# One transfer for a block's four key tiles, and a ring of five instead of six accumulators

## The chip, the cores and the metric

The kernel runs on the 8 cores of one Trainium2 chip. Every core runs the same program on its own part of the data, and no core waits for another. The time is device microseconds of the slowest core.

## The reference

One inference step of a one-layer streaming encoder. The prompt has 4 sequences of 8192 tokens, width 1024:

```python
proj = rmsnorm(x, norm_mix_g) @ w_in        # c_q 384, c_kv 256, k_rope 32, rg_x 512, rg_gate 512
c_kv, k_rope = rmsnorm(c_kv_raw, kv_norm_g), rope(k_rope_raw, pos)
...
s = q_lat . c_kv + q_rope . k_rope          # 8 heads, block-causal mask (chunks of 64), softmax, times c_kv
...
o_rg = h * gelu(rg_gate)                    # h_t = a_t h_{t-1} + u_t, a and u from gates on a causal conv
x = x + concat([o_mla, o_rg]) @ w_out
up = rmsnorm(x, norm_ffn_g) @ w_ffn_up      # 1024 -> 2 x 2816
upc = causal_dwconv(up, width 3)
x = x + (gelu(upc[..., :2816]) * upc[..., 2816:]) @ w_ffn_down
```

Beside the prompt there are 32 short samples of 16 tokens with caches of 2048 tokens; a core takes four of them. The outputs are the normalised rows, the caches and the recurrent states.

## The kernel before

**Data.** Two cores share a sequence of 8192 tokens. Both compute keys, values and the recurrence for all 16 blocks of 512 tokens (b = 0 to 15); each computes queries, attention, output projection and feed-forward only for its own eight blocks (k = 0 to 7, block b = 2k + 1). Attention of block k runs over 8 heads and k + 1 chunks of 1024 keys, so it grows with k.

**Keys and values of a block** (functions named K...). TensorE transposes the compressed latents (L1105, L1112), multiplies them with the key weights into four PSUM tiles `kn` (L1121, one for each pair of heads, p = 0 to 3) and with the value weights into four tiles (L1129). A key tile is copied to SBUF as bf16: even tiles by ScalarE into `KP[0]` (L847), odd ones by VectorE into `KP[1]` (L990). SyncE stores each with a DMA of its own to `kn_s` in DRAM (L801), 128 KB. A copy into a `KP` buffer first waits until the store of two tiles before, which read that buffer, has landed. The values go through `VX` to `vs_s` in one store of 520 KB for a block (L806), queued on SyncE behind the four key stores.

**Attention** (functions A_...). SyncE loads `KX` (64 rows of `kn_s` for one head, 1024 tokens, L1633, and 64 rows of rotary keys, L1636) and `VS` (L1642), three buffers each. The `KX` load waits for the stores of the head's own key tile in the chunk's two blocks. TensorE computes scores (L1654, L1655), ScalarE the exponentials (L1665), TensorE the products with the values (L1722).

**Recurrence** (R_...): weights `WR` are loaded for each block (L1365, L1368), multiplied at L1569 and L1594, gates at L1579 and L1584.

**Feed-forward** (F_, T_, G_, H_). Weights `WF` stream through five buffers (L1795); 22 pairs of up-projection tiles (L1948), in groups of 4, 4, 4, 4, 3 and 3: first the group's first halves, then its second halves. ScalarE moves a first half from PSUM into an accumulator of the ring `ACA` (L2003), VectorE adds the two further taps (L2030, L2035), ScalarE applies the gelu in place (L2053), and VectorE multiplies the two halves into `HT` (L2065), which frees the accumulator. Second halves use `ACB`, two buffers, filled by VectorE at L2023 for k = 0 to 6 and by ScalarE at L2003 for k = 7. Two `ACA` buffers are also scratch space of a norm (`NF`). The down-projection is L1967, the output projection L1927.

**Casts.** From 98 us to about 460 us of the span GpSimd issues DMAs that convert the f32 weights to bf16 copies in DRAM (L699), at most four under way.

**What sets the order.** Each function is a thread of steps for one engine. A planner (functions `forward`, `backward`, `plan`) plays all threads with a table of durations, picks at each engine the ready step with the most urgent priority, and works out new priorities from the end backwards over some rounds. The result is one fixed order of instructions for each engine; at run time each engine executes in that order and waits at semaphores. Each PSUM bank is given by the planner, too. So an edit in one thread can move instructions anywhere.

Of the kernel before, what the change touches and what calls it, by code (L numbers as in the profile page):

```python
# [7 lines left out]
BF16 = mybir.dt.bfloat16  # L8
# [17 lines left out]
NEGB = -30000.0  # L26
NPAIR = 22
ND = 80
NACA = 6
CAST0, CASTD, CASTN = 80, 4.2, 4  # L30
GROUPS = [range(0, 4), range(4, 8), range(8, 12), range(12, 16), range(16, 19), range(19, 22)]
UPL = [(j, s) for g in GROUPS for s in range(2) for j in g]
# [387 lines left out]
def build_program():  # L420
# [58 lines left out]
    kn_s = dscr("kn_s", [512, SEQ])  # L479
# [4 lines left out]
    def sb(name, shape, dt):  # L484
        return es.enter_context(nc.sbuf_tensor(name, list(shape), dt))
# [29 lines left out]
    KRB = sb("KRB", [128, 4, 128], BF16)  # L515
    KTC = sb("KTC", [128, 2, 512], BF16)
    KTRR = sb("KTRR", [128, 512], BF16)
    KP = [sb("KP%d" % i, [128, 512], BF16) for i in range(2)]
    VX = sb("VX", [128, 8, 4, 65], BF16)
    PTH = sb("PTH", [128, 512], BF16)  # L520
    T1 = PTH[:].bitcast(F32)[:, 0:128].rearrange("p (a b) -> p a b", a=4)
# [19 lines left out]
    OT = sb("OT", [128, 4, 512], BF16)  # L541
    ACA = [sb("ACA%d" % i, [128, 512], F32) for i in range(NACA)]
    ACB = [sb("ACB%d" % i, [128, 512], F32) for i in range(2)]
# [11 lines left out]
    PS = [PSA[:, i * 512:(i + 1) * 512] for i in range(8)]  # L555
    PSP = [PSA[:, i * 512:(i + 2) * 512] for i in range(7)]
    PSB = [PS[i].bitcast(BF16) for i in range(8)]
    banks = Banks()
    sigs = []

    def sig(name, slots=0):
# [17 lines left out]
        sig("L_" + n, s) for n, s in (("xd", 1), ("tabd", 1), ("dc", 1), ("dr", 1), ("hst", 1), ("hrd", 1),  # L579
                                      ("sfc", 1), ("xf", 7))]  # L580
    W_ckv, W_pkr, W_krs, W_kn, W_vs = [sig("W_" + n, s) for n, s in
                                       (("ckv", 2), ("pkr", 1), ("krs", 1), ("kn", 2), ("vs", 1))]
    W_xm, W_y, W_out, W_yd = sig("W_xm", 3), sig("W_y", 4), sig("W_out", 7), sig("W_yd", 8)

    C_dve, C_pool, C_act = sig("C_dve"), sig("C_pool"), sig("C_act")
# [1 line left out]
    K_act, K_pool, K_dve, K_pe = [sig("K_" + n) for n in ("act", "pool", "dve", "pe")]  # L587
# [17 lines left out]
    def at_p(b, f):  # L605
        return (b + f - 2.0) / 2.0
# [169 lines left out]
    def K_sp(q):  # L776
        for b in range(NBLK):
            own = b // 2 if b % 2 else None
            if b:
                q.wait_ge(*K_pool.at("krb", b - 1))  # L780
            q.e.dma_start(out=TABK[:], in_=tabk_d[b]).then_inc(*L_tabk.mark(b))
            yield at_p(b, 0.0) - 0.2
            if own is not None:
                for s in range(4):
                    t = 4 * b + s
                    q.wait_ge(*K_dve.at("ckv", t))
                    q.e.dma_start(out=pckv_d[own * 512 + s * 128:own * 512 + (s + 1) * 128, :],
                                  in_=CKV[t % 2][:]).then_inc(*W_ckv.mark(t))
                    yield at_p(b, 0.1 + 0.1 * s)
                q.wait_ge(*K_pool.at("kr", b))  # L790
                q.e.dma_start(out=pkr_d[own * 512:(own + 1) * 512, :].rearrange("(s p) e -> p s e", p=128),
                              in_=KR[:, :, :]).then_inc(*W_pkr.mark(b))
                yield at_p(b, 0.5)
            cs = slice(b * 512, (b + 1) * 512)
            q.wait_ge(*K_dve.at("ktr", b))
            q.e.dma_start(out=kr2_s[:, cs], in_=KTRR[64:128, :]).then_inc(*W_krs.mark(b))
            yield at_p(b, 0.5)
            for p in range(4):
                n = 4 * b + p
                q.wait_ge(*(K_dve if n % 2 else K_act).at("kp", n))  # L800
                q.e.dma_start(out=kn_s[p * 128:(p + 1) * 128, cs], in_=KP[n % 2][:]).then_inc(*W_kn.mark(n))  # L801
                yield at_p(b, 0.55 + 0.03 * p)
            if b == 1:
                q.wait_ge(*K_pool.at("one"))
            q.wait_ge(*K_act.at("vx", 4 * b + 3))
            q.e.dma_start(out=vs_s[:, :, 4 * b:4 * b + 4, :].rearrange("h p s d -> p h (s d)"),  # L806
                          in_=VX[:].rearrange("p h s d -> p h (s d)")).then_inc(*W_vs.mark(b))
            yield at_p(b, 0.9)
        q.wait_ge(*K_pool.at("krb", NBLK - 1))
        q.e.dma_start(out=TABK[:64, 0, :], in_=tabs_d).then_inc(*L_tabk.mark(NBLK))  # L810
        yield DEC
        q.wait_ge(*K_dve.at("ckv", NTILE))
        q.e.dma_start(out=sckv_d, in_=CKV[0][:64, :]).then_inc(*W_ckv.mark(NTILE))
        yield DEC
        q.wait_ge(*K_pool.at("kr", NBLK))
        q.e.dma_start(out=skr_d, in_=KR[:64, 0, :]).then_inc(*W_pkr.mark(NBLK))
        yield DEC
        for g in range(16):
            if g == 0:
                q.wait_ge(*W_pkr.at(NBLK))  # L820
                q.wait_ge(*K_pool.at("krb", NBLK))
            else:
                q.wait_ge(*K_pool.at("krc", g - 1))
            q.e.dma_start(out=KR[:], in_=ckr_d[g]).then_inc(*L_dr.mark(g))
            yield DEC + 0.02 + 0.005 * g
        q.wait_ge(*W_ckv.at(NTILE))
        yield 9.0
# [13 lines left out]

    def Kp_scalar(q):
        for m in range(0, 4 * NBLK, 2):
            if m >= 2:
                q.wait_ge(*W_kn.at(m - 2))
            q.wait_ge(*K_pe.at("kn", m))
            q.e.copy(out=KP[0][:], in_=PS[banks.of("kn", m)]).then_inc(*K_act.mark("kp", m))  # L847
            yield at_p(m // 4, 0.55 + 0.03 * (m % 4))

    def Kv_scalar(q):  # L850
# [133 lines left out]

    def Kp_vec(q):
        for m in range(1, 4 * NBLK, 2):
            if m >= 2:
                q.wait_ge(*W_kn.at(m - 2))
            q.wait_ge(*K_pe.at("kn", m))
            q.e.tensor_copy(out=KP[1][:], in_=PS[banks.of("kn", m)]).then_inc(*K_dve.mark("kp", m))  # L990
            yield at_p(m // 4, 0.55 + 0.03 * (m % 4))

    def Kv_vec(q):
# [631 lines left out]
    def A_sp(q):  # L1625
        for i, (k, h, c) in enumerate(ACH):
            p = h // 2
            if i >= 3:
                k3, h3, c3 = ACH[i - 3]
                q.wait_ge(*A_qk.at("s", k3, h3, 4 * c3 + 3))  # L1630
            q.wait_ge(*W_kn.at(8 * c + p))
            q.wait_ge(*W_kn.at(8 * c + 4 + p))
            q.e.dma_start(out=KX[i % 3][0:64, :], in_=kn_s[h * 64:(h + 1) * 64, c * 1024:(c + 1) * 1024]  # L1633
                          ).then_inc(*L_kn.mark(i))
            q.wait_ge(*W_krs.at(2 * c + 1))
            q.e.dma_start(out=KX[i % 3][64:128, :], in_=kr2_s[:, c * 1024:(c + 1) * 1024]).then_inc(*L_kr.mark(i))  # L1636
            yield a_prio(k, h, 4 * c - 4)
            if i >= 3:
                q.wait_ge(*A_av.at("v", k3, h3, 4 * c3 + 3))
            q.wait_ge(*W_vs.at(2 * c))  # L1640
            q.wait_ge(*W_vs.at(2 * c + 1))
            q.e.dma_start(out=VS[i % 3][:], in_=vs_s[h, :, c * 8:c * 8 + 8, :]).then_inc(*L_vs.mark(i))  # L1642
            yield a_prio(k, h, 4 * c - 4)
# [108 lines left out]
    XYY = XN2T[:].rearrange("p a s -> p (a s)").bitcast(F32).rearrange("p (a n) -> p a n", a=2)  # L1752
    NF = [XNF[:], ACA[NACA - 2][:].bitcast(BF16), ACA[NACA - 1][:].bitcast(BF16)]

# [226 lines left out]
    def ac_of(k, j, isb):  # L1981
        m = NPAIR * k + j
        return ACB[m % 2] if isb else ACA[m % NACA]

# [503 lines left out]
    for eng, names in order.items():  # L2488
        q = Eng(engines[eng])
# [177 lines left out]
```

## Time and profile before

| | us |
|---|---|
| median of 3 runs | 2720.36 (2719.21 to 2728.41) |
| the profiled execution | 2720.36 |
| its span, core 3 | 2719.2 |
| spans of the 8 cores | 2672.2 to 2719.2 |
| TensorE busy | 2447.9 (90%) |
| ScalarE busy | 2057.4 (76%) |
| VectorE busy | 1789.5 (66%) |

The profiled execution has the median's time, and 1.2 us of it lie outside the span. The shares are means over stages that differ: the first 480 us and the last 70 us are unlike the middle.

### The profile page before, as it was taken

The numbers are of one execution on the slowest core, as the hardware profiler recorded it, in microseconds if no ns is written. First come the engines' busy times: TensorE is split into PE (matmuls) and PEld (weight loads), VectorE is DVE, ScalarE is ACT, GpSimd is POOL, SyncE is SP. The second block draws the span as 40 slices with busy tenths as digits, with TensorE's granted clock in tenths as the row PEclk, the third lists the DMA queues.
The fourth block names the chain that finished last, engine by engine and source line by source line (L and its number), as shares of the span: only waits on it lengthen the run. The fifth ranks groups of instructions, "written<-read, shape, count | busy, mean of one in ns | idle before, by whom it ended". The sixth has DMA issues, their size and how long they took to land.

```text
span 2719.2 us, 69985 instructions; the slowest of 8 cores (2672.2 to 2719.2 us)
## 1 busy us (share of the span) xinstructions
PE 2447.9 (90%) x22440; PEld 1521.2 (56%) x22440; DVE 1789.5 (66%) x3269; ACT 2057.4 (76%) x2922; POOL 468.9 (17%) x1187
## 2 busy tenths in 40 slices
PE   4667888999999999999999999999998899998897
PEld 2233544475566556755576556765565655575645
DVE  4567797948966886678647665478633467547484
ACT  3376787647877987799878999789997888768552
POOL 4434332110112101201103001130100111012100
PEclk8778899999999999999999999999999999999998
DMA  9799999566557655775548555584455766577654
GB/s 191 140 151 158 197 173 195 159 188 183 156 154 214 182 155 148 193 199 155 162 130 242 143 160 149 134 249 140 144 150 109 232 149 152 145 208 234 187 153 137
DMA packets 291897, 462.39 MB, mean 170 GB/s; under 512 B 39772, under 2 KB 125596, under 8 KB 291544
## 3 DMA queue, kind: packets, MB, share of 16 engines
q1 hardware_dynamic: 268616, 428.98, 57.4%
q0 software_dynamic: 22928, 28.94, 8.4%
q8 instruction: 193, 3.16, 0.5%
q14 instruction: 160, 1.31, 0.2%
HBM read 438.22 MB, written 70.00 MB: 187 GB/s over the span
## 4 chain that ended last, share of the span: by engine, by line
PE 65%; DMA 11%; issue 7%; ACT 6%; DVE 5%; SPq 4%; POOL 2%; DVEq 0%; ACTq 0%; POOLq 0%
PE PSA L1948 17%; PE PSA L1967 11%; PE PSA L1722 7%; PE PSA L1654 7%; PE PSA L1655 7%; PE PSA L1927 3%; PE PSA L1569 3%; ACT PT L1665 2%; DMA WF<-wout_s 2%; DMA kn_s<-KP 1%; DMA W_UQX<-w_uqx 1%; PE PSA L1594 1%; PE PSA L1085 1%; PE PSA L1295 1%; PE PSA L1313 1%
## 5 line engine op out<-in xcount | busy, mean ns | idle before, releaser
L1665 ACT ACTIVATE PT<-PSA 128x1024 bf16<-128x1024 f32 (+2 forms) x1152 | 1110.9, 1000 | 247.7 <-PE PSA L1655 220.7
L1948 PE MATMUL PSA<-XN2T,WF 128*128 128x512 bf16 x2816 | 686.0, 383 | 21.4 <-DVE ACB L2035 8.7
L1722 PEld LDWEIGHTS PSA<-VS,PT 128*128 128x128 bf16 x8832 | 417.2, 98 | 230.0 <-issue 39.0
L1654 PE MATMUL PSA<-QT,KX 128*128 128x512 bf16 (+1 forms) x1152 | 435.3, 378 | 55.1 <-ACT PT L1665 45.2
L1722 PE MATMUL PSA<-VS,PT 128*128 128x65 bf16 x8832 | 458.6, 194 | 14.6 <-DMA VS<-vs_s 7.5
L1655 PE MATMUL PSA<-QT,KX 128*128 128x512 bf16 (+2 forms) x1152 | 428.3, 372 | 0.2 <-issue 0.2
L1948 PEld LDWEIGHTS PSA<-XN2T,WF 128*128 128x128 bf16 x2816 | 258.4, 98 | 303.4 <-issue 53.1
L1967 PE MATMUL PSA<-WF,HT 128*128 128x256 bf16 x2816 | 343.4, 274 | 12.6 <-DMA WF<-wdn_s 8.2
L1967 PEld LDWEIGHTS PSA<-WF,HT 128*128 128x128 bf16 x2816 | 269.3, 98 | 65.5 <-issue 15.5
L1654 PEld LDWEIGHTS PSA<-QT,KX 128*128 128x128 bf16 x1152 | 113.1, 98 | 129.5 <-issue 91.7
L2030 DVE SCALAR_TENSOR_TENSOR ACA<-PSA,CST,ACA 128x511 f32<-128x511 f32 x176 | 131.1, 745 | 78.3 <-ACT ACA L2003 71.8
L2003 ACT ACTIVATE ACA<-PSA,CST 128x512 f32<-128x512 f32 x176 | 138.3, 792 | 50.2 <-PE PSA L1948 48.8
L1498 DVE SCALAR_TENSOR_TENSOR XC<-RX,CST,XC 128x512 f32<-128x512 f32 (+1 forms) x204 | 147.1, 721 | 9.6 <-DVE XC L1492 0.5
L2023 DVE TENSOR_SCALAR ACB<-PSA,CST 128x512 f32<-128x512 f32 x154 | 123.8, 804 | 38.0 <-PE PSA L1948 37.2
L1569 PE MATMUL PSA<-XNT,WR 128*128 128x512 bf16 x512 | 134.0, 397 | 7.2 <-DMA WR<-wrgx_s 5.9
L2035 DVE SCALAR_TENSOR_TENSOR ACB<-PSA,CST,ACB 128x510 f32<-128x510 f32 x176 | 131.1, 745 | 10.9 <-DVE ACB L2030 0.5
L2035 DVE SCALAR_TENSOR_TENSOR ACA<-PSA,CST,ACA 128x510 f32<-128x510 f32 x176 | 131.0, 744 | 10.1
L1655 PEld LDWEIGHTS PSA<-QT,KX 128*128 128x128 bf16 x1152 | 113.6, 99 | 40.8 <-issue 3.1
L2030 DVE SCALAR_TENSOR_TENSOR ACB<-PSA,CST,ACB 128x511 f32<-128x511 f32 x176 | 131.1, 745 | 5.7 <-issue 0.3
L2065 DVE TENSOR_TENSOR HT<-ACA,ACB 128x512 bf16<-128x512 f32 x176 | 120.6, 685 | 5.0
L1665 ACT ACT_TABLE_LOAD x85 | 109.1, 1283 | 12.7 <-PE PSA L1655 7.2
L2053 ACT ACTIVATE ACA<-ACA 128x512 f32<-128x512 f32 x176 | 96.8, 618 | 20.9 <-DVE ACA L2042 20.4
(304 smaller groups left out, 3526.3 us busy)
## 6 DMA issues: line engine op xcount, KB each, us to landing
WF<-wup_s SPq DMA_DIRECT2D x352, 256.0 KB, 3.0
WF<-wdn_s SPq DMA_DIRECT2D x160, 256.0 KB, 3.4
VS<-vs_s SPq DMA_DIRECT2D x288, 130.0 KB, 3.3
KX<-kn_s SPq DMA_DIRECT2D x288, 128.0 KB, 3.4
KX<-kr_s SPq DMA_DIRECT2D x288, 128.0 KB, 3.7
XT<-xp SPq DMA_DIRECT2D x64, 512.0 KB, 6.3
WR<-wrgx_s SPq DMA_DIRECT2D x68, 256.0 KB, 6.4
WF<-wout_s SPq DMA_DIRECT2D x64, 256.0 KB, 9.5
```

What stands on the lines that cost most here:

```text
L1498: q.e.scalar_tensor_tensor(out=x, in0=r_x(c, b)[:, :, j:j + L], scalar=w[:, j:j + 1], in1=x, op0=ALU.mult, op1=ALU.add).then_inc(*R_dve.ma ...
L1569: i = q.e.matmul(PS[p][:, 0:N], WR[w % 3][:, k, :], xs[:, k, :], start=k == 0, stop=k == 7)
L1654: q.e.matmul(PSP[p][:, 0:n0], KX[i % 3][:, tt * 128:(tt + 1) * 128], QT[:, h, l0:512], start=True, stop=True)
L1655: q.e.matmul(PSP[p][:, n0:n0 + n1], KX[i % 3][:, (tt + 1) * 128:(tt + 2) * 128], QT[:, h, l1:512], start=True, stop=True).then_inc(*A_qk.m ...
L1665: q.e.activation(out=PT[m % 3][:, 0:n0 + n1], in_=PSP[banks.of("s", k, h, u)][:, 0:n0 + n1], func=AF.Exp, scale=SCALE).then_inc(*A_act.mar ...
L1722: i_ = q.e.matmul(PS[a][:, s * 65:s * 65 + 65], PT[m % 3][:, o_:o_ + 128], VS[i % 3][:, 2 * u % 8 + x, :], start=(u, x, s) == (0, 0, 0), s ...
L1948: i = q.e.matmul(PS[p], WF[w % 5][:, c * 128:(c + 1) * 128], XN2T[:, c, :], start=c == 0, stop=c == 7)
L1967: i = q.e.matmul(PS[p][:, s % 2 * 256:s % 2 * 256 + 256], HT[:, j, s * 128:(s + 1) * 128], WF[w % 5][:, j % 4 * 256:j % 4 * 256 + 256], st ...
L2003: i = q.e.activation(out=ac_of(k, j, isb)[:], in_=PS[p], func=AF.Identity, scale=CST[:, C_FCW + ch * 3 + 2:C_FCW + ch * 3 + 3], bias=CST[: ...
L2023: i = q.e.tensor_scalar(out=ac[:], in0=PS[p], scalar1=CST[:, C_FCW + ch * 3 + 2:C_FCW + ch * 3 + 3], scalar2=CST[:, C_FCB + ch:C_FCB + ch ...
L2030: q.e.scalar_tensor_tensor(out=ac[:, 1:512], in0=PS[p][:, 0:511], scalar=CST[:, C_FCW + ch * 3 + 1:C_FCW + ch * 3 + 2], in1=ac[:, 1:512], ...
L2035: q.e.scalar_tensor_tensor(out=ac[:, 2:512], in0=PS[p][:, 0:510], scalar=CST[:, C_FCW + ch * 3:C_FCW + ch * 3 + 1], in1=ac[:, 2:512], op0= ...
```

## The change

A block's key tiles get a buffer each, `KP` becomes one tensor of four tiles (4 KB instead of 2 KB a partition), and one DMA of 512 KB stores all four once the last is copied. A copy now waits only for the store of the block before (from b = 1 on), and a `KX` load waits for the whole block's store. The ring `ACA` has five buffers instead of six (2 KB less a partition), so the ScalarE step of pair m waits for the `HT` product of pair m - 5 instead of m - 6.

```diff
-NACA = 6
+NACA = 5
...
-    KP = [sb("KP%d" % i, [128, 512], BF16) for i in range(2)]
+    KP = sb("KP", [128, 4, 512], BF16)
...
-            for p in range(4):
-                n = 4 * b + p
-                q.wait_ge(*(K_dve if n % 2 else K_act).at("kp", n))
-                q.e.dma_start(out=kn_s[p * 128:(p + 1) * 128, cs], in_=KP[n % 2][:]).then_inc(*W_kn.mark(n))
-                yield at_p(b, 0.55 + 0.03 * p)
+            q.wait_ge(*K_act.at("kp", 4 * b + 2))
+            q.wait_ge(*K_dve.at("kp", 4 * b + 3))
+            q.e.dma_start(out=kn_s[:, cs].rearrange("(w p) t -> p w t", p=128), in_=KP[:, :, :]).then_inc(*W_kn.mark(b))
+            yield at_p(b, 0.6)
...
         for m in range(0, 4 * NBLK, 2):
-            if m >= 2:
-                q.wait_ge(*W_kn.at(m - 2))
+            if m >= 4:
+                q.wait_ge(*W_kn.at(m // 4 - 1))
             q.wait_ge(*K_pe.at("kn", m))
-            q.e.copy(out=KP[0][:], in_=PS[banks.of("kn", m)]).then_inc(*K_act.mark("kp", m))
+            q.e.copy(out=KP[:, m % 4, :], in_=PS[banks.of("kn", m)]).then_inc(*K_act.mark("kp", m))
...
-            q.wait_ge(*W_kn.at(8 * c + p))
-            q.wait_ge(*W_kn.at(8 * c + 4 + p))
+            q.wait_ge(*W_kn.at(2 * c))
+            q.wait_ge(*W_kn.at(2 * c + 1))
```

The VectorE copy is changed in the same way as the ScalarE copy. No matmul, activation or vector instruction is added or taken away; SyncE issues 1980 DMAs instead of 2028. From the key store on, line numbers of the changed kernel are smaller by one.

The planner lays out everything anew. On SyncE, around the stores of block 1 (`KX0` is the first load of attention k = 0), before:

```order
L796 DMA kr2_s<-KTRR 64x512
L801 DMA kn_s<-KP0 128x512
L801 DMA kn_s<-KP1 128x512
L1368 DMA WR1<-wrgg_s 128x1024
L1633 DMA KX0<-kn_s 64x1024
L1636 DMA KX0<-kr2_s 64x1024
L1795 DMA WF1<-wout_s 128x1024
L801 DMA kn_s<-KP0 128x512
L1365 DMA WR2<-wrgx_s 128x1024
L1795 DMA WF2<-wout_s 128x1024
L801 DMA kn_s<-KP1 128x512
L806 DMA vs_s<-VX 128x8x260
```

and after:

```order
L796 DMA kr2_s<-KTRR 64x512
L1794 DMA WF1<-wout_s 128x1024
L1364 DMA WR2<-wrgx_s 128x1024
L1794 DMA WF2<-wout_s 128x1024
L800 DMA kn_s<-KP 128x4x512
L1794 DMA WF3<-wout_s 128x1024
L1794 DMA WF4<-wout_s 128x1024
L805 DMA vs_s<-VX 128x8x260
L781 DMA TABK<-tabk 128x128
L1632 DMA KX0<-kn_s 64x1024
```

The first `KX` load stood between the key stores and now stands behind the key store and the value store.

On SyncE, around the stores of block 3 (the `KX0` load here is the first of attention k = 1 that reads this block), before:

```order
L796 DMA kr2_s<-KTRR 64x512
L801 DMA kn_s<-KP0 128x512
L801 DMA kn_s<-KP1 128x512
L1633 DMA KX0<-kn_s 64x1024
L1636 DMA KX0<-kr2_s 64x1024
L801 DMA kn_s<-KP0 128x512
L801 DMA kn_s<-KP1 128x512
L709 DMA XT1<-xp 128x1024
L806 DMA vs_s<-VX 128x8x260
```

and after:

```order
L796 DMA kr2_s<-KTRR 64x512
L800 DMA kn_s<-KP 128x4x512
L1632 DMA KX0<-kn_s 64x1024
L1635 DMA KX0<-kr2_s 64x1024
L805 DMA vs_s<-VX 128x8x260
L781 DMA TABK<-tabk 128x128
```

Here the `KX` load still stands directly behind the store that it waits for, and the value store behind it.

On TensorE, behind the key matmuls of block 1, before:

```order
L1121 MATMUL PSA<-KTC,W_UKP 128x512 x4
L1129 MATMUL PSA<-W_UV,KTC 128x512 x8
L1304 MATMUL PSA<-IDB,CQN 128x128 x3
L1569 MATMUL PSA<-XNT,WR2 128x512 x4
L1313 MATMUL PSA<-CQNT,W_UQX 128x512 x3
L1569 MATMUL PSA<-XNT,WR2 128x512 x4
L1313 MATMUL PSA<-CQNT,W_UQX 128x512 x21
L1654 MATMUL PSA<-QT,KX0 128x512
```

and after, ahead of the first scores:

```order
L1303 MATMUL PSA<-IDB,CQN 128x128 x3
L1312 MATMUL PSA<-CQNT,W_UQX 128x512 x24
L1578 MATMUL PSA<-XCB,W_RGA 128x512
L1583 MATMUL PSA<-XCB,W_RGI 128x512
L1150 MATMUL PSA<-CKVB,PTH 128x257 x4
L1578 MATMUL PSA<-XCB,W_RGA 128x512
L1583 MATMUL PSA<-XCB,W_RGI 128x512
L1593 MATMUL PSA<-XNT,WR0 128x512 x8
L1593 MATMUL PSA<-XNT,WR1 128x512 x8
L1568 MATMUL PSA<-XNT,WR2 128x512 x8
L1653 MATMUL PSA<-QT,KX0 128x512
```

The first scores have moved behind 24 matmuls of the recurrence (L1593, L1568). Over the run as a whole the stages keep their order: the blocks of keys, attention and feed-forward begin at nearly the same shares of TensorE's work, and behind the last attention the orders are alike.

## Rows read from the trace of the kernel before

**Rows 1.** The page: span, then busy time and share of each engine

```profile
span 2719.2 us, 69985 instructions; the slowest of 8 cores (2672.2 to 2719.2 us)
PE 2447.9 (90%) x22440; PEld 1521.2 (56%) x22440; DVE 1789.5 (66%) x3269; ACT 2057.4 (76%) x2922; POOL 468.9 (17%) x1187
```

**Rows 2.** Stretches: length; busy PE, PEld, DVE, ACT, POOL; granted clock, DMA share, GB/s

```profile
104.00:140.00 36.00, 23.14 (x106) 10.75 (x107) 22.58 (x39) 13.49 (x24) 12.77 (x33) 0.74 0.77 122
140.00:276.00 136.00, 96.15 (x690) 50.71 (x689) 93.40 (x181) 92.27 (x151) 51.80 (x117) 0.84 0.98 157
276.00:480.00 204.00, 172.64 (x1299) 96.55 (x1296) 167.26 (x286) 155.83 (x228) 66.10 (x150) 0.95 0.98 190
480.00:2652.00 2172.00, 2060.82 (x19673) 1298.67 (x19671) 1427.27 (x2629) 1745.23 (x2417) 287.41 (x764) 0.99 0.61 170
```

**Rows 3.** Tile KP: its store; idle before its copies; who waited; store to landing

```profile
L801 SPq DMA_DIRECT2D kn_s<-KP x64: 319/326/1613, 52.3 to 2027.3; - x64
...
  DMA kn_s<-KP: 43.7, 10
...
  PE PSA L1313: 8.2, 2
  PE PSA L1584: 5.1, 1
  PE PSA L1129: 1.6, 1
  PE PSA L1927: 0.9, 1
...
DMA to landing us min/median/max: 1.7/6.9/19.3
```

**Rows 4.** Timeline of SyncE's queue at block 1: start, us, line, DMA

```profile
114.47 1.28 SPq L801 DMA_DIRECT2D kn_s<-KP  x2
...
126.14 0.48 SPq L1633 DMA_DIRECT2D KX<-kn_s  x1
...
127.94 0.38 SPq L801 DMA_DIRECT2D kn_s<-KP  x1
...
131.51 0.38 SPq L806 DMA_DIRECT2D vs_s<-VX  x1
...
150.94 0.32 SPq L1642 DMA_DIRECT2D VS<-vs_s  x1
```

**Rows 5.** Timeline of ScalarE and TensorE behind block 1

```profile
126.20 0.59 ACT L847 CAST KP<-PSA 128x512 bf16<-128x512 f32 x1 [7.20 <-DMA kn_s<-KP]
126.93 1.44 PE L1313 MATMUL PSA<-CQNT,W_UQX 128*128 128x512 bf16 x3 [6.77 <-ACT KP L847]
...
159.52 0.71 PE L1722 MATMUL PSA<-VS,PT 128*128 128x65 bf16 x10 [5.46 <-DMA VS<-vs_s]
```

**Rows 6.** The stretch behind that stall, columns as in rows 2

```profile
127.00:137.00 10.00, 9.85 (x34) 3.86 (x33) 6.37 (x11) 2.21 (x6) 2.57 (x7) 0.71 0.81 152
```

**Rows 7.** SyncE's queue at block 3

```profile
258.58 0.52 SPq L801 DMA_DIRECT2D kn_s<-KP  x1
...
267.95 0.45 SPq L1633 DMA_DIRECT2D KX<-kn_s  x1
...
275.45 0.37 SPq L806 DMA_DIRECT2D vs_s<-VX  x1
```

**Rows 8.** DMA issues: the value store: count, KB, median us to landing

```profile
vs_s<-VX SPq DMA_DIRECT2D x16, 520.0 KB, 7.2
```

**Rows 9.** The ring: idle before L2003; the last up-projection's stretch; its tightest place

```profile
  DVE HT L2065: 9.9, 9
...
2584.00:2652.00 68.00, 66.41 (x306) 28.76 (x305) 61.37 (x114) 38.59 (x89) 0.73 (x2) 1.00 0.52 151
...
2615.32 0.68 DVE L2065 TENSOR_TENSOR HT<-ACA,ACB 128x512 bf16<-128x512 f32 x1
...
2615.94 0.84 ACT L2003 ACTIVATE ACA<-PSA,CST 128x512 f32<-128x512 f32 x1
```

More of the change, by code:

```diff
@@ L581, in build_program @@
     W_ckv, W_pkr, W_krs, W_kn, W_vs = [sig("W_" + n, s) for n, s in
-                                       (("ckv", 2), ("pkr", 1), ("krs", 1), ("kn", 2), ("vs", 1))]
+                                       (("ckv", 2), ("pkr", 1), ("krs", 1), ("kn", 1), ("vs", 1))]
     W_xm, W_y, W_out, W_yd = sig("W_xm", 3), sig("W_y", 4), sig("W_out", 7), sig("W_yd", 8)
@@ L986, in Kp_vec @@
         for m in range(1, 4 * NBLK, 2):
-            if m >= 2:
-                q.wait_ge(*W_kn.at(m - 2))
+            if m >= 4:
+                q.wait_ge(*W_kn.at(m // 4 - 1))
             q.wait_ge(*K_pe.at("kn", m))
-            q.e.tensor_copy(out=KP[1][:], in_=PS[banks.of("kn", m)]).then_inc(*K_dve.mark("kp", m))
+            q.e.tensor_copy(out=KP[:, m % 4, :], in_=PS[banks.of("kn", m)]).then_inc(*K_dve.mark("kp", m))
             yield at_p(m // 4, 0.55 + 0.03 * (m % 4))
```

## The prediction

> **What bounds the kernel now.** I began with the page's busy shares [rows 1]: TensorE is busy for 2447.9 of 2719.2 us, no other engine is above 76%. So the end moves almost only by the 271 us in which TensorE idles, or by what adds to them. The table of stretches says where they lie [rows 2]. From 480 to 2652 us, 80% of the span, TensorE is busy for 2060.8 of 2172 us (95%) at a granted clock of 0.99 and the DMA share is 0.61; the 111 us of idle time there are spread over eight blocks. Ahead of that TensorE is busy for 23.1 of 36 us, then 96.2 of 136, then 172.6 of 204, and the DMA engines are filled to 0.98 from 140 to 480 us by the casts and the loads. In an in-order program whose middle is bound by TensorE, time gained in the first 480 us is kept to the end unless something there is bound by another resource. That something can be the DMA engines, and it is the open question of this case.
>
> Then I read what the two edited places cost today. The view of the tile KP [rows 3] says that ScalarE and VectorE stood idle for 43.7 us in 10 waits on earlier `kn_s` stores, and who waited for the copies in turn: TensorE, for 8.2 + 5.1 + 1.6 + 0.9 us. The timeline shows the largest case [rows 4, 5]: the first two key stores of block 1 go out at 114.47 us, the third copy waits 7.2 us and starts at 126.20, and TensorE, whose next matmul needs the PSUM bank of that tile, stands for 6.77 us until 126.93. The rest of the KP idle time hides behind other work of TensorE.
>
> **The change, part by part.**
>
> *Copies without a wait.* A copy now waits only for the store of the block before. Blocks are 50 us or more apart (114.47 for block 1, 258.58 for block 3 [rows 4, 7]; 16 blocks from 52.3 to 2027.3) and a store takes 19.3 us at the longest [rows 3], so this wait is always over. TensorE gets back what it lost to the copies: 8.2 + 5.1 + 1.6 + 0.9 = 15.8 us, nearly all of it (14.9) before 280 us. ScalarE and VectorE get 43.7 us back, of which only these 15.8 were on the path.
>
> *What follows the copies at block 1.* The third and fourth key stores went out only at 127.94 and later, the value store behind them at 131.51, and the `VS` load waited for it until 150.94, 19.4 us after [rows 4]; TensorE then stood 5.46 us more for that load [rows 5]. In the new order the value store no longer has a `KX` wait ahead of it, so it can go out some 10 us earlier. That can give back up to 5.5 us more. Also, behind the 6.77 us stall the granted clock is 0.71 for 10 us [rows 6], a mix of the two levels 1.2 and 2.4 GHz: the same 9.85 us of matmuls would take 9.85 x 0.71 = 7.0 us at the full level, 2.9 us less. I do not put these 8.4 us into the sum: both need the DMA engines or a stretch without another stall, and DMA share 0.98 says that other waits stand close behind. They are the upper bound: 15.8 + 8.4 = 24.
>
> *The store in one piece.* 48 DMA issues of SyncE go, each 0.326 us (median, [rows 3]), 16 us of SyncE's time, worth nothing by themselves: SyncE is mostly waiting. The bytes stay. What gets later is the landing of the first tile, on which a `KX` load waits. Where the load is far behind the store (every block from 5 on, where over twenty other issues lie between) this costs nothing; the cover is those issues. At block 1 the load now stands behind the value store. At block 3 it still stands directly behind the key store, with the value store, the table, and then the first `WF` loads of feed-forward 0's output projection queued behind it. Before, SyncE stood from 258.58 to 267.95 for the first tile [rows 7]. Now the store can go only after the fourth copy, which without waits ends at about 263, and a 520 KB store takes 7.2 us by its median and 19.4 at block 1 [rows 4, 8]: the load goes at 270 to 282, 2 to 14 us later. The value store behind it comes at 271 to 283 against 275.45, so from 4 us earlier to 8 later. TensorE has queries and recurrence to do there, so I take 3 us between 0 and 8, from the middle of the value store's delay.
>
> The rows give a median of 6.9 us for 128 KB and 7.2 for 520 KB [rows 3, 8], and I stay with them. Against them stands the Trainium skill (DMA: Bandwidth & Descriptors, Anatomy of one DMA — SWDGE (gpsimd) path): about 2 us fixed plus the bytes at 436 GB/s, by which, as an estimate, 512 KB would land in 3.2 us, 128 KB in 2.3, and the sum would be 2706, without the 3 us.
>
> *The shorter ring.* Today no first half waits for a product in the ring of six; ScalarE's 9.9 us of waits on L2065 all lie before `ACB` copies of the last stage [rows 9]. With five, the step of pair m needs the product of pair m - 5. I compared these times for all 176 steps: in k = 0 to 6 the product was done at least 1.4 us before the step, mostly 8 to 30 us. In the last up-projection the tightest places repeat once for each of two groups: the product ends at 2615.32 + 0.68 = 2616.00, the step began at 2615.94. A step would wait 0.1 us plus the signal, twice; TensorE there is busy 66.4 of 68 us and has eight banks to run ahead. Cost 0 to 1 us, I take 1 with the other uses of the ring. The ring gives nothing either: it pays for the 2 KB of `KP`.
>
> *The new order.* The plan is drawn anew, and every engine's order differs in the small. I find no engine with more work: the same matmuls, activations and vector instructions, and the stages keep their order. One difference speaks for it: at block 1, 24 matmuls of the recurrence stand before the first scores, which covers the wait for `KX`. I give it no sign and 10 us of spread either way.
>
> Sum against the profiled execution, which is also the median: 2720.4 - 15.8 + 3 + 1 = 2708.6; **I say 2708**.
>
> **The rivals.**
> *The DMA engines absorb it.* From 140 to 480 us the share is 0.98, so if the loads and casts of that stretch are the limit, computing sooner only means waiting longer for `XT`, `WR` and `WF`. For it: TensorE idles 71 us there with hardly a wait on KP left after 280 us. Against: its stall of 6.8 us at block 1 falls at a DMA share of 0.77 [rows 2], and VectorE too is busy for 167 of 204 us, so part of the limit is compute. Then a few us of block 1 stay, and with the spread the time is 2714 to 2726, about 2719.
> *More than the stalls.* The early value store and the clock come on top: 2720.4 - 24 = 2696, 2688 to 2700.
> *Slower: SyncE behind the whole-block store.* At block 3 the load waits 14 us longer, as at the slow end (19.4 us to land), and TensorE runs out of queries and recurrence, with value store, `VS` and `WF` loads all queued behind the one wait. If at the same time the DMA engines absorb the 15.8 us, it is 2720 + 8 to 14 = 2728 to 2734, and 2731 as its time, more with a poor new order. It decides from the point at which the block-3 store lands later than some 12 us after its issue.
> *Slower: the ring binds.* If the new order puts a first half ahead of a product that it needs, each group of the last up-projection loses a VectorE pair, 61.4 us over some 17 pairs in the stretch = 3.6 us, five times: 2738. The last stage's order is unchanged, which speaks against.
> *No effect on the copies,* as the wait for the block before could take over: ruled out by 50 us against 19.3.
>
> **Chances.** Forecast (2700 to 2714): 0.44. Absorbed: 0.20. More than the stalls: 0.18. SyncE's wait: 0.16. Ring: 0.02. A measurement of this kernel can tell about 0.5% from no change, so faster means below 2706.8 and slower above 2734.0. Faster: 0.18 and half of the forecast, 0.22, is 0.40. Slower: 0.02 and 0.10 of SyncE's wait with a poor order, 0.12. Within: 0.48. The range of 8 in 10 is 2692 to 2732: it leaves out the end of the large gain (0.06) and most of the slow cases (0.13).
>
> **What would show it.** Right: no wait of `KP` copies on `kn_s` stores; no TensorE wait on L846 or its VectorE twin; the stretch 104 to 140 fuller and the first `VS` load near 140; feed-forward 0 beginning some 10 us earlier; L2003 waits on L2065 near 10 us and only in the last stage; from 480 us on the same busy time of TensorE. Wrong: a SyncE wait of over 12 us on `kn_s` near 270 us with TensorE idle behind it; TensorE waits on `WF`, `WR` or `XT` in 200 to 480 us that were not there (absorbed); or idle time in the middle that differs by more than the first 480 us gain, which would mean that the new order and not the stores decides.

## The result, and the profile after

The changed kernel takes 2739.28 us (median of 6 runs, 2732.49 to 2748.56) beside 2722.45 us for the kernel before in the same runs: ratio 1.0062, 95% interval 1.0037 to 1.0087, 17 us slower. I had said 2708 with a range up to 2732. Every ratio leaves out the executions in which the cores of one die ran at a lower clock and some per cent longer.

The profiled execution took 2732.49 us. Its page, span and busy time, to be read beside [rows 1] (378 of TensorE's 22440 matmuls have no record here, so its busy time is low by as much; the weight loads are complete and equal before and after):

```profile
span 2731.4 us, 69480 instructions; the slowest of 8 cores (2695.3 to 2731.4 us)
...
PE 2418.9 (89%) x22062; PEld 1521.2 (56%) x22440; DVE 1782.9 (65%) x3269; ACT 2054.9 (75%) x2920; POOL 466.0 (17%) x1187
```

The stretches, columns as in [rows 2]:

```profile
104.00:140.00 36.00, 24.43 (x114) 11.40 (x115) 24.97 (x46) 19.08 (x36) 15.83 (x42) 0.76 1.00 165
140.00:276.00 136.00, 84.97 (x621) 47.39 (x632) 85.77 (x166) 86.77 (x140) 53.00 (x115) 0.84 0.88 149
276.00:480.00 204.00, 162.90 (x1212) 91.70 (x1232) 158.11 (x275) 145.52 (x219) 64.56 (x148) 0.92 0.95 177
480.00:2652.00 2172.00, 2040.49 (x19412) 1302.33 (x19751) 1428.09 (x2638) 1750.78 (x2414) 285.53 (x767) 0.99 0.63 172
```

The stretch at block 1 is a little fuller (24.4 for 23.1 us), and the next two are emptier, also on VectorE, of which no record is missing: 85.8 for 93.4 us, then 158.1 for 167.3. The view of the tile KP, to [rows 3], and the ring's line, to [rows 9]:

```profile
L800 SPq DMA_DIRECT2D kn_s<-KP x16: 370/376/607, 61.8 to 2048.3; - x16
...
  PE PSA L1120: 0.3, 1
...
DMA to landing us min/median/max: 2.9/6.4/21.8
```

```profile
  DVE HT L2064: 12.1, 11
```

The copies no longer wait for a store, and TensorE's waits for them went from 8.2 + 5.1 + 1.6 + 0.9 us to 0.3. So the edit does what it says, and the stalls that I had counted are gone. The time is not. SyncE's queue shows one place where it went, block 3, beside [rows 7]:

```profile
273.75 0.38 SPq L800 DMA_DIRECT2D kn_s<-KP  x1
291.27 0.45 SPq L1632 DMA_DIRECT2D KX<-kn_s  x1
291.82 0.54 SPq L1635 DMA_DIRECT2D KX<-kr_s  x1
292.45 0.54 SPq L805 DMA_DIRECT2D vs_s<-VX  x1
```

and TensorE's timeline there:

```profile
256.51 0.63 PE L1654 MATMUL PSA<-QT,KX 128*128 128x512 bf16 x1 [16.78 <-ACT PT L1664]
...
300.97 0.63 PE L1654 MATMUL PSA<-QT,KX 128*128 128x512 bf16 x1 [12.28 <-DMA KX<-kr_s]
```

The whole-block store takes 17 us to land, SyncE stands behind it with the value store queued, and TensorE idles 12.28 us for the keys. This is core 4, where it is worst: over the eight cores TensorE's wait for KX in 210 to 330 us lies between 0 and 12.3 us, 5.8 in the mean. The 16.78 us before that are of another kind: ScalarE, which makes PT (the exponentials), stood for the store of a latent tile (issued at 232.39 or before, so that it took at least 21 us to land), and everything behind it stood too:

```profile
253.60 0.39 ACT L837 ACTIVATE CKV<-PSA 128x256 f32<-128x256 f32 x1 [16.22 <-DMA pckv<-CKV]
```

### The profile page after: what moved, and what is told of

Same layout as the page of the kernel before. It is cut to its first block, busy times and chain, and to the rows that moved or that the text cites. A ratio compares the mean times of both kernels' runs of the same rounds, so it can differ in the third digit from the quotient of the medians.

```text
span 2731.4 us, 69480 instructions; the slowest of 8 cores (2695.3 to 2731.4 us)
## 1 busy us (share of the span) xinstructions
PE 2418.9 (89%) x22062; PEld 1521.2 (56%) x22440; DVE 1782.9 (65%) x3269; ACT 2054.9 (75%) x2920; POOL 466.0 (17%) x1187
## 4 chain that ended last, share of the span: by engine, by line
PE 63%; issue 9%; DMA 8%; DVE 8%; ACT 8%; SPq 2%; POOL 2%; DVEq 0%; ACTq 0%; POOLq 0%
PE PSA L1947 15%; PE PSA L1966 10%; PE PSA L1654 7%; PE PSA L1721 7%; PE PSA L1653 6%; PE PSA L1926 4%; ACT PT L1664 3%; PE PSA L1568 3%; DMA pckv<-CKV 2%; DMA KX<-kr_s 1%; PE PSA L1084 1%; DMA kn_s<-KP 1%; SPq L781 1%; PE PSA L1593 1%; PE PSA L1294 1%
## 5 line engine op out<-in xcount | busy, mean ns | idle before, releaser
L1947 PE MATMUL PSA<-XN2T,WF 128*128 128x512 bf16 x2734 | 668.8, 381 | 24.1 <-DVE ACB L2034 5.7
L1654 PE MATMUL PSA<-QT,KX 128*128 128x512 bf16 (+1 forms) x1147 | 426.8, 372 | 54.6 <-ACT PT L1664 26.1
L1653 PE MATMUL PSA<-QT,KX 128*128 128x512 bf16 (+1 forms) x935 | 352.1, 377 | 54.6 <-ACT PT L1664 39.1
L2002 ACT ACTIVATE ACA<-PSA,CST 128x512 f32<-128x512 f32 x176 | 138.3, 791 | 56.9 <-PE PSA L1947 55.2
L1568 PE MATMUL PSA<-XNT,WR 128*128 128x512 bf16 x493 | 129.1, 396 | 11.5 <-DMA WR<-wrgx_s 7.4
```

What stands on the lines that cost most here:

```text
L1568: i = q.e.matmul(PS[p][:, 0:N], WR[w % 3][:, k, :], xs[:, k, :], start=k == 0, stop=k == 7)
L1653: q.e.matmul(PSP[p][:, 0:n0], KX[i % 3][:, tt * 128:(tt + 1) * 128], QT[:, h, l0:512], start=True, stop=True)
L1654: q.e.matmul(PSP[p][:, n0:n0 + n1], KX[i % 3][:, (tt + 1) * 128:(tt + 2) * 128], QT[:, h, l1:512], start=True, stop=True).then_inc(*A_qk.m ...
L1947: i = q.e.matmul(PS[p], WF[w % 5][:, c * 128:(c + 1) * 128], XN2T[:, c, :], start=c == 0, stop=c == 7)
L2002: i = q.e.activation(out=ac_of(k, j, isb)[:], in_=PS[p], func=AF.Identity, scale=CST[:, C_FCW + ch * 3 + 2:C_FCW + ch * 3 + 3], bias=CST[: ...
```

## The experiments

All ratios are to the kernel before, run on the same chip in the same rounds; its median there was 2714.69, 2730.05, 2725.54, 2719.19 and 2732.22 us in the five groups of runs, so ratios and not times are compared. The time is that of the slowest core, which scatters; where a difference is small I add the mean of the eight cores' spans, averaged over the same executions, which is known to 2 to 5 us. An edit can be tried *in the old order*: the planner is given the unedited threads, and the edit is live only when the instructions are written out. Each engine then has the same instructions in the same order as before, and only waits, buffers and transfers differ. In the same way an edit can be undone in the new order.

### The parts, one at a time

**e3, the ring alone**, in the old order.

```diff
-                n = 2 if isb else NACA
+                n = 2 if isb else NACA if banks.live else 6   # NACA = 5
```

> Order of before, two KP buffers and four stores as before; only the ring is five instead of six. My prediction priced it at 0 to 1 us. Theories A and B: same as before within 2 us. Theory C (the ring costs it): 10 to 17 us above before.

Measured 1.0000 (0.9972 to 1.0027). The ring has no cost that these runs can show, within 0.3%.

**e1, four buffers** and the ring, in the old order, with a store for each tile at its old place.

```diff
-            if m >= 2:
-                q.wait_ge(*W_kn.at(m - 2))
+            if m >= (4 if banks.live else 2):
+                q.wait_ge(*W_kn.at(m - (4 if banks.live else 2)))
```

> Every engine's order of before, word for word; key copies into four buffers (they wait for the store of four tiles before), each tile stored by its own DMA at its old place, ring of five. If the new order costs the time (theory A), the edits themselves give back up to the 15.8 us of TensorE's waits: 0 to 16 us below before, 2706 to 2722. If the ring or the missing waits cost it (theory C), 10 to 20 us above before.

Measured 0.9994 (0.9970 to 1.0017), 8 us faster to 5 us slower: the 15.8 us do not come back. The mean core agrees: 2691.4 us before, 2691.8 in e3, 2690.9 in e1.

**e2, the whole-block store** on top of e1, in the old order, at the place of the second tile's store or as soon behind it as the copies allow.

```diff
-                q.e.dma_start(out=kn_s[p * 128:(p + 1) * 128, cs], in_=KP[:, p, :])
+                q.e.dma_start(out=kn_s[:, cs].rearrange("(w p) t -> p w t", p=128), in_=KP[:, :, :])
```

> As the run of the old order with four buffers and ring of five, but the four tiles of a block go in one DMA, at the place of the old second store (behind it the KX load of blocks 1 and 3 waits for the whole store). Theory A (the new order costs it): within 5 us of the four-store run and not above before. Theory B (the store in one piece costs it, SyncE stands behind it at blocks 1 and 3): 8 to 20 us above the four-store run, and above before.

Measured 1.0216 (1.0179 to 1.0252), some 60 us. TensorE's waits for KX in the first 480 us are 23.9 us (mean of the 8 cores) for 1.7 in e3, and from 480 us on it waits 14.7 us for WF of the output projection (1.8 in e3) and 11.1 for VS (0.8). A `KX` load that stood between the key stores now holds up SyncE until the last copy and the whole store are through, with all weight loads behind it. In the changed kernel's own order most of this is gone: that is what the new order is for.

**e4, the new order with four stores**: the changed kernel's order on every engine, but four stores of a tile each in the place of the one, and each KX load waiting only for its own tile.

```diff
-            q.e.dma_start(out=kn_s[:, cs].rearrange("(w p) t -> p w t", p=128), in_=KP[:, :, :])
+            for p in range(4):
+                q.e.dma_start(out=kn_s[p * 128:(p + 1) * 128, cs], in_=KP[:, p, :])
```

> Every engine's order of the changed kernel, but at the place of the one store four DMAs of one tile each, and a KX load waits for its own tile alone. Theory A (the order): same as the changed kernel, 15 us above before, give or take 5. Theory B (the one piece): most of the loss is gone, at before or below.

Measured 1.0050 (1.0022 to 1.0078). So, step by step: the ring 1.0000, four buffers 0.9994, the new order 1.0050, the whole-block store 1.0062. The order accounts for 0.0056 of 0.0062, 15 us, give or take 10; the mean core has 13.8 us (2704.7 in e4 for 2690.9 in e1). The store's 0.0012, 3.3 us, is the difference of two groups of runs and uncertain by 0.4%, so the times alone do not tell it from nothing. The traces do show its wait: at block 3 (210 to 330 us) TensorE's mean wait for KX is 5.8 us in the changed kernel and 2.0 in e4, 3.8 us less.

The order's 15 us do not stand in any one wait. All waits of TensorE together are 129.1 us up to 480 us and 103.7 behind that in e1, and 132.1 and 102.3 in e4 (means of the cores). Where the rest goes is open.

### Why the removed waits bring nothing

Core 4 at the same place in e3 and e1, which differ in the copy waits alone. TensorE at block 1 in e3 and then the first scores:

```profile
125.45 1.44 PE L1313 MATMUL PSA<-CQNT,W_UQX 128*128 128x512 bf16 x3 [4.70 <-ACT KP L847]
...
133.75 0.38 PE L1654 MATMUL PSA<-QT,KX 128*128 128x512 bf16 x1
...
159.84 1.42 PE L1722 MATMUL PSA<-VS,PT 128*128 128x65 bf16 x23 [6.23 <-DMA VS<-vs_s]
```

and in e1:

```profile
122.83 4.82 PE L1313 MATMUL PSA<-CQNT,W_UQX 128*128 128x512 bf16 x21
143.81 0.58 PE L1654 MATMUL PSA<-QT,KX 128*128 128x512 bf16 x1 [16.17 <-DMA KX<-kr_s]
...
164.78 0.40 PE L1722 MATMUL PSA<-VS,PT 128*128 128x65 bf16 x8 [1.96 <-ACT GS L1427]
```

The queries are done 6 us earlier (127.65 for 133.9), and then TensorE waits 16 us for keys that were not late in e3. That is the worst of the eight cores, though: the waits for KX in the first 480 us of e1 are 0.8 to 19.7 us, and by the median of the cores the first scores start 5 us earlier in e1 than in e3 (126.7 for 131.9 us). In the next stretch the wait moves on ScalarE: in e3 it stood 4.34 us for the key store, in e1 it stood 7.05 for the load of an input tile.

```profile
276.06 0.59 ACT L847 CAST KP<-PSA 128x512 bf16<-128x512 f32 x1 [4.34 <-DMA kn_s<-KP]
```

```profile
236.70 1.06 ACT L717 ACTIVATE XNP<-XT 128x1024 bf16<-128x1024 f32 x1 [7.05 <-DMA XT<-xp]
```

The first is from e3, the second from e1. Summed over the view of the waits in 0 to 480 us, mean of the 8 cores, in us (XT loads of inputs, pckv stores of latents and kn_s stores of keys are ScalarE's waits in 180 to 276 us, the others TensorE's; n0 and n1 are described below):

| waits for | e3 | e1 | e4 | after | n0 | n1 |
|---|---|---|---|---|---|---|
| KP copies | 12.8 | 1.6 | 0 | 0 | 5.1 | 1.6 |
| KX loads | 1.7 | 7.1 | 11.9 | 15.7 | 0.1 | 0.9 |
| PT (ScalarE) | 18.8 | 25.4 | 20.1 | 21.6 | 19.7 | 19.3 |
| ScalarE: kn_s stores | 8.6 | 0 | 0 | 0 | 0.9 | 0 |
| ScalarE: XT loads, pckv stores | 0.2 | 8.2 | 12.1 | 12.6 | 0 | 0 |
| all TensorE waits | 135.6 | 129.1 | 132.1 | 139.3 | 117.2 | 112.2 |

11.2 us of waits for copies go from e3 to e1, 5.4 of KX and 6.6 of PT come. The 1.6 us that stay in every run of the old order with four buffers are TensorE's wait for a VectorE copy that itself waits for no store; the prediction counted them among what comes back. The other waits fall too, so that the sum falls by 6.5 us. But one trace is one execution. The kernel before has the order and the buffers of e3 and a sum of 129.7 us; and the mean cores of these two traces are 9.4 us apart, where those of all executions are 0.9 apart. So the single rows show where the waits move, and the sums are too loose to say how much of 11.2 us is lost.

**m0 and m1, the keys early.** Is it the chain store, landing, load of block 1's keys that takes the wait over? Here the KX loads of attention k = 0 read the same number of bytes of weights that have long been in DRAM, with two buffers (m0) and with four (m1), old order. The scores of k = 0 are then not the reference's.

```diff
+            if banks.live and k == 0:
+                q.wait_ge(*L_rgx.at(0))
+                q.e.dma_start(out=KX[i % 3][0:64, :], in_=wrgx_s[0:64, 0].rearrange("p k n -> p (k n)"))
```

> The kernel before in its own order with one dependence cut: for attention k = 0 the key loads read weights that have long been there (wrgx_s, same bytes and rows) instead of the keys, so they wait for no store of block 1; scores of k = 0 are not those of the reference. Copies still wait on their stores, two KP buffers. In e1 the copy waits were gone (12.3 us to 0, mean of the 8 cores, first 480 us), but TensorE's waits for KX grew by 5.5 us and for the exponentials' PT by 6.6. Theory chain (the keys of block 1 come back from DRAM too late in any case, which hid behind the copy waits): with two buffers the copy waits still stand there, 0.998 to 1.000 of before, and it is m1 against this kernel that counts. Rival full (all the DMA engines are late in that stretch, whichever load it is): as before, 0.999 to 1.001.

> The same cut in e1: old order, four KP buffers, no copy wait, four stores, and the key loads of k = 0 wait for no store. The scores of k = 0 are not those of the reference. Theory chain: now the 12 us of copy waits come back, at least those of block 1 (8 to 10 us of them): 0.995 to 0.997 of before, and 8 us or more below m0; TensorE waits under 2 us for KX in the first 480 us where e1 had 7.1. Rival full: the time stands at e1's 0.999 and another load (VS, WR, WF) takes the wait.

Measured 1.0014 (0.9976 to 1.0051) and 1.0002 (0.9961 to 1.0043). The ratios alone are too wide to exclude 8 us; the mean cores are not: 2706.2 us in m0 and 2705.3 in m1, uncertain by 6 to 7 us. So the theory of the chain is unlikely as the whole reason, and the waits say the same. TensorE's waits for copies fall from 16.5 us to 1.6, and those for KX, PT and VS rise by almost as much: KX from 2.0 to 6.4 us (4.2 of it on the early loads, none of which waits for a key store of block 1), PT from 19.3 to 27.8, VS from 6.5 to 8.2. All waits of TensorE go from 139.4 to 137.9.

**n0 and n1, light casts.** From the fifth cast on GpSimd moves a quarter of the bytes, and the weight loads read the first four cast tiles, so the weights are wrong; n0 has two buffers, n1 four, both in the old order.

```diff
+            pr = 32 if banks.live and i > 3 else 128
-            q.e.dma_start(out=w_tile(*x, wout_s, wup_s, wdn_s), in_=w_tile(*x, w_out_d, w_up_d, w_dn_d)
+            q.e.dma_start(out=w_tile(*x, wout_s, wup_s, wdn_s)[:pr], in_=w_tile(*x, w_out_d, w_up_d, w_dn_d)[:pr]
```

> The kernel before in its own order, with a quarter of the casts' bytes from the fifth cast on (32 of 128 rows a tile), and all loads of feed-forward and output projection weights taken from the first four cast tiles, same bytes: the weights are wrong from there on. Theory full (the DMA engines are the limit of the first 480 us, so that any wait removed comes back as another DMA wait): the first 480 us shrink by 10 us or more, 0.993 to 0.997 of before; the waits of copies on their stores fall from 12 us to under 4 by themselves. If compute is the limit there instead: 0.998 to 1.000.

> The same light casts in e1: old order, four KP buffers, no copy wait, four stores. Theory full: with free DMA engines the stores land fast, so what the four buffers save is what is left of the copy waits, 0 to 4 us against the two-buffer kernel with light casts, and no DMA wait takes their place. If instead something in the order (and not the DMA engines) ate e1's gain: TensorE waits for KX or PT grow again by what the copy waits gave, and the two kernels are equal.

Measured 0.9934 (0.9904 to 0.9963) and 0.9894 (0.9864 to 0.9923). n0 alone is 18 us faster than the kernel before; its copy waits fall to 5.1 us, where I had expected under 4. The stretch 180 to 276 us of core 4, columns as in [rows 2], in e1 and then in n1:

```profile
180.00:276.00 96.00, 72.47 (x528) 40.39 (x528) 68.71 (x135) 64.92 (x112) 45.23 (x103) 0.85 0.88 155
```

```profile
180.00:276.00 96.00, 84.27 (x674) 50.20 (x673) 76.65 (x151) 71.70 (x118) 43.53 (x101) 0.95 0.72 146
```

TensorE is busy for 84 of 96 us instead of 72 (mean of the cores 83 for 75), at a DMA share of 0.72 instead of 0.88, and in this stretch ScalarE waits for no XT load or pckv store any more; nor does TensorE wait for VS in the first 480 us. This is the lighter traffic's doing, with two buffers as with four (82 us in n0). What the four buffers add is n1 against n0, 0.9894 / 0.9934 = 0.9960, 11 us and more than the 0 to 4 us that I had expected, but uncertain by 0.4%; the mean cores are 5.1 us apart (2679.9 and 2674.8). The table has their copy waits going from 5.1 to 1.6 us with hardly a wait in their place.

So the waits of three pairs of runs speak for full DMA engines as what absorbs the removed waits: with them a copy wait is one of several places where the same lateness shows, with less traffic it is not. The times lean the same way, 5.1 us gained in n1 and 0.9 in e1 by the mean core, but each is uncertain by some 4 us, so they do not prove it.

The Trainium skill (DMA: Bandwidth & Descriptors, Anatomy of one DMA — SWDGE (gpsimd) path) has about 2 us and the bytes at 436 GB/s, as an estimate 2.3 us for a 128 KB store; that is its fit for DMAs issued by GpSimd, and these stores are issued by SyncE. On core 4 the median landing is 6.9 us in e1 and 3.9 in n1 (5.2 and 3.8 on core 0): with less other traffic the rows move towards that figure.

### The order as a draw

The planner plays six rounds and keeps the one with the shortest span by its own table; I call that span its forecast. It was 2561.7 us for the kernel before and 2567.9 for the changed one. A nudge of its priorities by at most 0.2 us gives other orders: over 24 seeds the best of six rounds lies between 2556.2 and 2571.5 for the code before (mean 2563.8), and between 2554.7 and 2576.1 for the changed code (mean 2565.9; five more seeds include as5 with 2553.6). bs131 and as108 are the best of 32 further seeds each, with 14 rounds. So the edit hardly moves the forecast, and chance moves it by 15 to 20 us. These runs ask whether the chip follows.

```diff
-ROUNDS = 6
+ROUNDS = 24            # a24; 4 in b4; 14 in bs131 and as108
...
+    rng = random.Random(5)     # the seed: 5, 10, 29, 9, 131, 108
...
-            prio[x[0]][x[1]] = late[j]
+            prio[x[0]][x[1]] = late[j] + rng.uniform(-0.2, 0.2)
```

(a24 and b4 have only the first line, the others the seed.)

> The kernel before, unchanged but for the planner's rounds, 4 instead of 6: it takes the order of the fourth round (own forecast 2566.6 us) instead of the fifth (2561.7). No buffer, store or ring is touched; 497 rows of the order differ against 549 for the change itself. Theory draw: slower by about the forecast's 5 us, 1.001 to 1.004, at any rate a difference of the size of the change's own (within 15 us) with no edit at all. Theory edit: 1.000.

> The kernel before without any edit of buffers, stores or ring; the planner's priorities get a random nudge of up to 0.2 us in each round, seed 29, of 24 seeds the one with the lowest forecast (2556.2 us; the kernel before 2561.7; the 24 lie between 2556.2 and 2571.5 with a mean of 2563.8). Theory draw (the order is one draw of many and the forecast tells good from bad): 0.996 to 0.999, like a24's 0.9964 with the edit in it. Theory edit (a24's gain came from the four buffers): 1.000. Rival noise (draws differ, the forecast does not tell): 0.996 to 1.006.

> As bs29, seed 9, the highest forecast of the 24 (2571.5 us, 9.8 above the kernel before). Theory draw: 1.002 to 1.006, as much slower as the changed kernel was, with nothing of the change in it. Theory edit: 1.000. Rival noise: 0.996 to 1.006.

> The changed kernel whole, with one number changed: the planner takes the best of 24 rounds instead of 6. Its own forecast of the span falls from 2567.9 to 2555.2 us (the kernel before has 2561.7, and none of 24 further rounds betters that). Theory draw (the order is one draw among many, the kernel before holds a lucky one, and the planner's forecast tells good from bad): 12 us less than the changed kernel, 0.997 to 1.002 of before. Theory edit (the one store and four buffers cost what was measured, whatever the order): 1.005 to 1.007 again. If the planner's forecast says nothing on the chip: anywhere between 0.997 and 1.012.

> The changed kernel whole, the planner's priorities nudged by up to 0.2 us, seed 5: forecast 2553.6 us, the lowest of 29 seeds (changed kernel as given 2567.9, kernel before 2561.7). Theory draw: like a24 and bs29, 0.994 to 0.998 of before. Theory edit (one store and shorter ring cost 0.6% in any order): 1.002 or more. Rival noise (the forecast does not tell): 0.998 to 1.006.

> The same with seed 10: forecast 2576.1 us, the highest of the 29, 8.2 above the changed kernel as given. Theory draw: 1.005 to 1.011. Rival noise: like the changed kernel or below, 0.998 to 1.006.

> The kernel before without any edit, 14 rounds and the seed (131) with the lowest forecast of 32: 2552.0 us, 9.7 below the kernel before. Theory draw: 0.993 to 0.997. Rival noise: 0.998 to 1.004.

> The changed kernel, likewise 14 rounds and the best of 32 seeds (108): 2550.5 us, 17.4 below the changed kernel as given. Theory draw, edit worth nothing: within 0.3% of bs131, 0.993 to 0.997 of before. If the four buffers bring something once the order is as good: 0.3% or more below bs131. If the one store costs something: 0.3% or more above bs131.

| kernel | forecast, us | ratio (95%) |
|---|---|---|
| bs131, no edit | 2552.0 | 0.9962 (0.9935 to 0.9988) |
| bs29, no edit | 2556.2 | 0.9956 (0.9925 to 0.9988) |
| the kernel before | 2561.7 | 1 |
| b4, no edit | 2566.6 | 0.9989 (0.9960 to 1.0019) |
| bs9, no edit | 2571.5 | 1.0005 (0.9975 to 1.0035) |
| as108, edit | 2550.5 | 0.9921 (0.9893 to 0.9950) |
| as5, edit | 2553.6 | 0.9980 (0.9959 to 1.0001) |
| a24, edit | 2555.2 | 0.9964 (0.9931 to 0.9997) |
| the changed kernel | 2567.9 | 1.0062 (1.0037 to 1.0087) |
| as10, edit | 2576.1 | 1.0046 (1.0022 to 1.0070) |

Orders of one and the same code differ by 0.5% without the edit and by 1.4% with it, more than the edit was to bring. The forecast tells much of it: a straight line through the ten has a slope of 0.0004 for each us of forecast (1.1 us of time) and a correlation of 0.84. Six of the eight draws came out faster than expected: b4 and bs9 clearly, bs29, a24, as10 and as108 just below their ranges. I had counted from the kernel before, which is itself some 0.2% slower than the line; so it is no lucky draw, and the line is loose. With a term for the edit in the fit, the edited orders lie 0.0016 above the others at equal forecast, no more than that term's own standard error of 0.0015. The one pair made for it on one chip, as108 against bs131, says 0.9921 / 0.9962 = 0.9959, in favour of the edit (mean cores 2684.9 and 2700.4, 0.6%), but each is a single draw. Taken together, the edit's own worth is between a gain of some 0.5% and a loss of 0.2%, and is not settled.

**h1 and h2, where the new order loses.** Each engine follows one kernel's order until feed-forward 0 begins (planner time 280 us) and the other's for what is left; four buffers, four stores, ring of five. The PSUM banks are given anew.

```diff
+        forced[e] = head + rest   # head: FIRST's names up to CUT; rest: SECOND's, without those in head
-    order, span, banks.given, banks.before, _ = forward(threads, best[1], True)
+    order, span, banks.given, banks.before, _ = forward(threads, prio, True, forced)
```

> Both kernels' plans are made, and every engine follows the changed kernel's order until feed-forward 0 begins (about 340 us of the trace) and the old order for all that is left by then. Four key buffers, four stores a block, ring of five, as in e1 and e4; the PSUM banks are given again. Theory start (the new order loses its 10 us in the blocks ahead of feed-forward 0, where block 0's first key copy came 9 us later): 1.004 to 1.006 of before, about 2727. Theory middle (the loss builds up in the feed-forwards, where the orders differ in the small): 0.998 to 1.001. Theory no place (what counts is that any redraw differs, by seam and banks too): anything within 0.5%.

> The reverse: the old order until feed-forward 0 begins, the changed kernel's for the rest. Theory start: 0.998 to 1.001, like e1. Theory middle: 1.004 to 1.006, like e4.

Measured 0.9987 (0.9958 to 1.0015) with the new order first and 1.0016 (0.9989 to 1.0043) with the new order last: h1 lies where the loss in the middle had put it, h2 in neither of its two ranges. That speaks against a loss in the start, though ScalarE's first key copy of block 0 comes 9 us later there (median of the cores, 59.5 us in e4 for 50.5 in e3). The intervals of the ratios overlap; the mean cores do separate the two, 2705.8 us in h1 and 2714.0 in h2, beside 2706.7 before. So the later part carries 7 us of the loss, about half, and the rest shows in neither part alone; the seam and the banks are new in both.

## Why the prediction was wrong

**"TensorE gets back what it lost to the copies: 15.8 us."** The first step that failed. The waits did go, as said, and the blocks are far enough apart; but e1 has 0.9994, so of 15.8 us some 2 come back (8 at most). (1.6 of the 15.8 were misread: that wait was for no store.) I had the likely reason on the page, the DMA share of 0.98, as a rival with 0.20. My argument against it was that the stall at block 1 fell at a share of 0.77. That was the mean of a stretch of 36 us, which cut finer is uneven:

```profile
104.00:114.00 10.00, 6.70 (x34) 3.65 (x35) 5.68 (x11) 4.12 (x10) 7.47 (x17) 0.59 0.49 99
114.00:120.00 6.00, 5.30 (x36) 2.66 (x35) 5.11 (x12) 4.21 (x6) 0.69 (x3) 1.00 0.96 101
120.00:127.00 7.00, 0.23 (x2) 0.10 (x2) 3.35 (x4) 0.80 (x3) 2.04 (x7) 0.68 0.76 151
```

The low share lies ahead of the key stores (0.49); while they were under way it was 0.96 and then 0.76. Neither figure says that the next load would be quick. A row of the sum should have asked, for each removed wait, what the waiting engine needs next and when that lands: KX at block 1 is issued at 119.4 us in the kernel before and at 119.3 in e1 (medians of the cores), though the copies wait no more. How far the full DMA engines are the reason is argued above from waits, not proved by times.

**"I give it no sign and 10 us of spread either way."** The step that sets the sign of the miss. The new order costs 0.0056, 15 us, outside my spread of 10 (e4 against e1, uncertain by 10 us itself; the mean core has 13.8). The forecasts of the two plans, 6.2 us apart and computed by the kernel's own code, would have given a sign: by the slope above 7 of these 15 us. The other 8 are not explained by it, and no wait of the traces shows them.

**"So I take 3 us between 0 and 8"** for the whole-block store: 0.0012, 3.3 us, uncertain by 0.4%, so that the agreement to 0.3 us is luck; but the place is right, block 3, with 3.8 us of wait. Also the mark for the slower rival, a landing later than some 12 us after the issue, was met on the slowest core with 17 us. But e2 shows how much hung on the new order: the same store in the old order costs 60 us.

**"Cost 0 to 1 us, I take 1"** for the ring: no change in e3, within 0.3%. In the changed kernel L2002 waits for HT for 12.1 us, 11 times, beside 9.9 us, 9 times.

**The extra 8.4 us** (value store and clock) stayed out of the sum, rightly: TensorE waits for VS 1.6 us instead of 5.3 in the first 480 us (mean of the cores), and 1.8 in e4, but KX takes the place.

**Of what was to show it**, the KP waits and the ring came as said; the first VS load near 140 us came at 158.93, and feed-forward 0 began 7.8 us later instead of 10 earlier (its first `ACA` copy, median of the cores).

With the measured steps in the place of mine the sum is 2720.4 + 0 (ring) - 1.6 (buffers) + 15.2 (order) + 3.3 (store) = 2737. That it meets 1.0062 x 2720.4 is no proof of the parts, as each step is the difference of two measured ratios. What it shows is the size of each miss: 14 us too much given back, and 15 us of order put at nothing.

## What to carry to other kernels

Before a wait is counted as time to be had, follow what its engine does next: where the DMA engines were full, a removed wait on one transfer came back in large part as waits on others (e1, m1), and less traffic was worth more than the buffers (n0). Where a planner orders the work, any edit draws the order anew, and two draws here differ by up to 1.4%; so compare the edit in a frozen order, or over several draws, and look at the planner's own forecast before the chip's time. The same lottery can be played to win: the changed kernel with the best of 32 seeds (as108) is at 0.9921, 21 us faster than the kernel before and the fastest full kernel of this study.

## What was not expected

A store of 512 KB in one piece lands as fast as one of 128 KB by the median (6.4 for 6.9 us) and at the longest (21.8 for 19.3) on the slowest cores. And to leave out three quarters of the casts' bytes, which are all over by 460 us, is worth 18 us, more than any of the edits in the old order: the traffic of a stretch that takes a sixth of the span.
